# Interleaving each expert's down chunks with the last up chunks of the next step in an fp32 mixture-of-experts kernel

## Chip, cores and metric

One core of one Trainium2 chip runs the whole layer in one launch. The metric is device time in microseconds (us), the median of several executions.

## The reference, cut to what matters

One layer over 512 tokens of width 1024: a mixer (state-space part and differential attention), then a mixture of experts, then a gated projection and a norm. The experts are what the change touches:

```python
for each of 32 experts e, for the tokens xb routed to it (top 4 of 32 per token):
    hu   = xb @ w_up[e] + b_up[e]                  # 1024 x 2048, fp32
    gate = min(hu[..., ::2], 7);  up = clip(hu[..., 1::2], -7, 7)
    act  = (up + 1) * gate * sigmoid(1.702 * gate)
    y    = act @ w_down[e] + b_down[e]             # 1024 x 1024, fp32
    out[token] += y * gate_of(token, e)
```

Every expert's weights (8 MB up, 4 MB down) are read once from HBM.

## The kernel before

**Steps.** The experts are sorted by load and taken in pairs of steps. A step serves one expert. Its tokens sit in groups: FRONT has 64 rows; BACK_WIDE is a second group of 64 rows; BACK is one of 32 rows. A SMALL step has FRONT alone, a LARGE step FRONT and BACK_WIDE, a MIDDLE step FRONT and BACK. The first of a pair is, in order, MIDDLE, LARGE, SMALL, LARGE, SMALL and then eleven times MIDDLE; the second is always SMALL. Steps 0 to 9 are written out; steps 10 to 31 are a loop (L1390 closes it) over eleven MIDDLE-SMALL pairs.

**Chunks.** The up weights come in 8 chunks of 1 MB, called U0 to U7 here, the down weights in 4 chunks of 1 MB, D0 to D3. The buffer `ring` has one slot for each: 8 for U, 4 for D. On TensorE the tokens' activations are the stationary operand and the weights stream past, so FRONT uses tiles of 128 x 64 of the array (two at once, side by side) and BACK tiles of 128 x 32 (four at once). In an up chunk with two groups their order alternates with the chunk's number, F B then B F, so that neighbours share a tile shape; a down chunk runs F B B F.

**TensorE's order in step i** (`expert_step`, L1360): U0 to U3 of step i (`up_chunk`); `turn_a`, which transposes the activations of step i-1; U4 to U7; `turn_x`, which transposes the gathered tokens of step i+1; `down` of step i-1 (a small bias matmul on `down_hot`, then D0 to D3); `sum_idx`, small matmuls that find the token numbers of step i+2. Ahead of U0 of each step stands a bias matmul on `up_hot`. All chunks' matmuls have the line L1313, transposes L1291, `sum_idx` L1285.

**Who waits for whom.** `turn_x` and `turn_a` write PSUM banks 6 and 7. ScalarE copies them out (`copy_x` L902, `copy_a` L907) and raises `xT_ready` or `aT_ready`. `sum_idx`, which uses bank 6 too, and U0 wait for `copy_x`; `down` waits for `copy_a`. U0 also waits until VectorE has clamped the up results of the step before (L1784, L1785). `copy_y` (L916) takes the down result to the buffer `yg`, and GpSimd scatters it to HBM; the next `copy_y` waits until that scatter has landed. ScalarE's order in step i is `copy_a`, `copy_x`, sigmoid, `copy_y`.

**Loads.** All weights are issued from one queue, SyncE's, in order: U0 to U7 of step i (L497), each when TensorE has used the same slot in step i-1 (`up_used`), then D0 to D3 of step i-1 (L505), each when D of step i-2 has been used (`down_used`). So a slot is reloaded as soon as it is free, in the order in which chunks are used.

Of the kernel before, what the change touches and what calls it, by code (L numbers as in the profile page):

```python
# [55 lines left out]
def hybrid_ssd_diffattn_moe_ple_kernel(  # L56
# [4 lines left out]
    T, D = x.shape[1], x.shape[2]  # L61
    NT = T // P
    KD = D // P
# [38 lines left out]
    UP_CHUNKS, DOWN_CHUNKS = KD, KD // 2  # L102
# [3 lines left out]
    DOWN_SLOT = UP_CHUNKS  # L106
# [20 lines left out]
    with ctx:  # L127
        place = {}

        def sb(name, shape, dt=F32):  # L130
            place[name] = -(-nc.sbuf_base // 32) * 32
            return ctx.enter_context(nc.sbuf_tensor(name, shape, dt))

        def sem(name):
            return ctx.enter_context(nc.semaphore(name))


        ring = sb("ring", [P, SLOTS, SLOT])
# [169 lines left out]
        down_loaded = [sem(f"down_loaded{c}") for c in range(DOWN_CHUNKS)]  # L308
# [91 lines left out]
        down_used = sem("down_used")  # L400
# [57 lines left out]
        def _(sp):  # L458
# [37 lines left out]
            def load_up(e, k):  # L496
                sp.dma_start(ring[:, k, :], w_up[0, e, k * P:(k + 1) * P, :] if isinstance(e, int)  # L497
                             else w_up[0, bass.ds(e, 1), k * P:(k + 1) * P, :].rearrange("a p n -> (a p) n")
                             ).then_inc(up_loaded[k], 16)

            def load_down(e, c):
                rows = slice(c * 2 * P, (c + 1) * 2 * P)
                src = (w_down[0, e, rows, :] if isinstance(e, int)
                       else w_down[0, bass.ds(e, 1), rows, :].rearrange("a q n -> (a q) n"))
                sp.dma_start(ring[:, DOWN_SLOT + c, :].rearrange("p (f n) -> p f n", f=2),  # L505
                             src.rearrange("(f p) n -> p f n", p=P)).then_inc(down_loaded[c], 16)
# [38 lines left out]
            def expert_at(i):  # L545
                return sp.value_load(block_expert[0:1, i:i + 1] if isinstance(i, int) else block_expert[0:1, bass.ds(i, 1)],
                                     min_val=0, max_val=E - 1)

            def load_up_of(i):
                e = expert_at(i)  # L550
                for k in range(UP_CHUNKS):
                    sp.wait_ge(up_used, (i - 1) * UP_CHUNKS + k + 1)
                    load_up(e, k)

            def load_down_of(i):
                e = expert_at(i)
                for c in range(DOWN_CHUNKS):
                    sp.wait_ge(down_used, (i - 1) * DOWN_CHUNKS + c + 1)
                    load_down(e, c)
# [1 line left out]
            sp.wait_ge(experts_ready, 1)  # L561
            load_up_of(1)
            with sp.Fori(2, 2 * PEELED) as i:
                load_up_of(i)
                load_down_of(i - 1)
            sp.wait_ge(tables_ready, 1)
            with nc.allow_non_contiguous_dma(reason="gain by partition"):
                sp.dma_start(gple, g_ple.rearrange("o (k p) -> p (o k)", p=P)).then_inc(gain_loaded, 16)
            n = (sp.value_load(extra_count[0:1, 0:1], min_val=0, max_val=EXTRA) + PAIRS) * 2
            with sp.Fori(2 * PEELED, n) as i:  # L570
                load_up_of(i)
                load_down_of(i - 1)
            load_down_of(n - 1)


# [451 lines left out]
        def _(pe):  # L1027
# [54 lines left out]
            for k in range(KD):  # L1082
                for part, (w, h) in enumerate(((wdt_hi, h_hi), (wdt_lo, h_hi), (wdt_hi, h_lo))):
                    last = mm(ps[0:NH, 2, :], w[:, k, :], h[:, k, :], start=(k == 0 and part == 0), stop=(k == KD - 1 and part == 2))
# [4 lines left out]
            for j in range(NT):  # L1089
                last = nc.tensor.transpose(ps[:, 2, j * NH:(j + 1) * NH], dt_rows[:, j * P:(j + 1) * P], ident[0:NH, 0:NH])  # L1090
# [49 lines left out]
            g = G_QK  # L1140
# [11 lines left out]
            for c in range(NT):  # L1152
# [5 lines left out]
                for t in range(XT):  # L1158
                    last = nc.tensor.transpose(ps[:, 6 + c % 2, t * P:(t + 1) * P], zs[:, c, t * P:(t + 1) * P], ident[:])
# [57 lines left out]
            def project_mix(j, ks):  # L1217
                for c in range(4):
                    w = dense(OUT_SLOT + c)
                    for k in ks:  # L1220
                        last = mm(ps[:, 2 * (j % 2) + c // 2, (c % 2) * WCOL:(c % 2 + 1) * WCOL],  # L1221
                                  hT[:, k, j * P:(j + 1) * P], w[:, k, :], start=(k == 0 and c % 2 == 0),
                                  stop=(k == KD - 1), skip_group_check=True)
                return last
# [8 lines left out]
            for j in range(NT):  # L1233
# [3 lines left out]
                last = project_mix(j, range(XT if j == 0 else 0, KD))  # L1237
# [22 lines left out]
            for j in range(NT):  # L1260
                for k in range(2):
                    last = nc.tensor.transpose(ps[:, 2 + k, j * P:(j + 1) * P], p_rows[:, j, k * P:(k + 1) * P], ident[:])
            last.then_inc(p_turned, 1)
            pe.wait_ge(logit_rows_ready, 1)
            for j in range(NT):
                last = nc.tensor.transpose(ps[:, 1, j * E:(j + 1) * E], logit_rows[:, j * P:(j + 1) * P], ident[0:E, 0:E])
# [7 lines left out]
            last = mm(ps[:, 0, NT * E:(NT + 1) * E], ones[:], earlier[:, NT, :], start=True, stop=True)  # L1274
# [19 lines left out]
            def turn_x(i, groups):  # L1294
                pe.wait_ge(gathered[0], 16 * (i + 1))
                if len(groups) > 1:
                    pe.wait_ge(gathered[1], after_second(i))
                pe.wait_ge(idx_read, i + 1)
                if not is_static(i, 2):
                    pe.wait_ge(aT_ready, i - 1)  # L1300
                turn_rows_of(xg, groups, x_turned)
# [7 lines left out]
            def across(g, bank, stationary, moving, start=False, stop=False):  # L1309

                n = moving.shape[1] // g.parts
                for p in range(g.parts):
                    last = mm(ps[p * g.rows:(p + 1) * g.rows, bank, 0:n], stationary, moving[:, p * n:(p + 1) * n],  # L1313
                              start=start, stop=stop, skip_group_check=True)
                return last
# [5 lines left out]
            def aT_of(g, k):  # L1321
                b, p, c = k // (2 * g.parts), k // 2 % g.parts, k % 2
                at = g.at + (2 * b + c) * P + p * g.rows
                return aT[:, at:at + g.rows]

            def up_chunk(i, k, groups):
                if k == 0:
                    pe.wait_ge(xT_ready, i + 1)
                    pe.wait_ge(up_hot_ready, i + 1)
                    if is_static(i, 1):  # L1330
                        pe.wait_ge(bias_ready, 1)
                        pe.wait_ge(experts_ready, 1)
                    else:
                        pe.wait_ge(gate_clamped, i)
                        pe.wait_ge(up_clamped, i)
                    for g in groups:
                        for b in range(g.banks):
                            across(g, g.up + b, up_hot[:, 0:g.rows], bias_tab[:, b * g.parts * BANK:(b + 1) * g.parts * BANK], start=True)
                pe.wait_ge(up_loaded[k], 16 * (i + 1))
                for g in groups if k % 2 == 0 else groups[::-1]:  # L1340
                    for b in range(g.banks):
                        last = across(g, g.up + b, xT_of(g, k), ring[:, k, b * g.parts * BANK:(b + 1) * g.parts * BANK], stop=(k == KD - 1))
                last.then_inc(up_used, 1)

            def down(i, groups):
                pe.wait_ge(aT_ready, i + 1)
                pe.wait_ge(down_hot_ready, i + 1)
                if not is_static(i, 1):
                    pe.wait_ge(y_ready, i)
                for g in groups:  # L1350
                    across(g, g.down, down_hot[:, 0:g.rows], bias_tab[:, 2 * D:3 * D], start=True)
                for c in range(DOWN_CHUNKS):
                    pe.wait_ge(down_loaded[c], 16 * (i + 1))
                    for f in range(2):
                        for g in groups if f == 0 else groups[::-1]:
                            last = across(g, g.down, aT_of(g, 2 * c + f), ring[:, DOWN_SLOT + c, f * D:(f + 1) * D],
                                          stop=(c == DOWN_CHUNKS - 1 and f == 1))
                    last.then_inc(down_used, 1)

            def expert_step(i, groups, before, after):  # L1360
                if before is None:
                    sum_idx(i + 1, after)
                for k in range(KD // 2):
                    up_chunk(i, k, groups)
                if before is not None:
                    turn_a(i - 1, before)
                for k in range(KD // 2, KD):
                    up_chunk(i, k, groups)
                turn_x(i + 1, after)
                if before is not None:  # L1370
                    down(i - 1, before)
                sum_idx(i + 2, groups_of(i + 2) if isinstance(i, int) else groups)

            sum_idx(0, groups_of(0))
# [1 line left out]
            for j in range(NT):  # L1376
                last = nc.tensor.transpose(ps[0:2 * E, 1, j * P:(j + 1) * P], by_expert[:, j, :], ident[:])
# [726 lines left out]
```

## Time and profile before

| | us |
|---|---|
| median of 3 runs | 1440.34 |
| lowest to highest | 1438.43 to 1440.76 |
| the profiled execution: time | 1439.79 |
| its span, first to last instruction | 1438.0 |
| steps 0 to 31 on TensorE (from the first up chunk to the last down chunk) | 352.5 to 1356.1 |

Times inside the trace count from the start of the span; 1.8 us of the profiled execution's time lie outside it.

### The profile page before, as it was taken

How to read it: one execution, taken by the hardware profiler on the slowest of the kernel's cores; microseconds unless marked ns; L12 is line 12 of the kernel's file. 1: busy time of each engine (PE TensorE's matmuls, PEld its weight loads, DVE VectorE, ACT ScalarE, POOL GpSimd, SP SyncE). 2: the span in 40 equal slices, each digit the busy share in tenths (PEclk: the TensorE clock that was granted, in tenths of full speed). 3: DMA queues.
4: the chain of work that ended last, by engine and by line, in shares of the span. 5: the costliest groups of instructions: out<-in, count | busy, mean ns of one | idle time of the engine just before them, and what ended most of it. 6: DMA issues, size and time to landing. Idle time of an engine off the chain costs nothing.

```text
span 1438.0 us, 19622 instructions
## 1 busy us (share of the span) xinstructions
PE 1319.9 (92%) x7316; PEld 590.7 (41%) x7316; DVE 475.7 (33%) x1171; ACT 262.9 (18%) x427; POOL 101.7 (7%) x122
## 2 busy tenths in 40 slices
PE   4999986996999999979899999999999999999986
PEld 3877873883333333322222223223222223323365
DVE  5636668445932112112111112121111211211266
ACT  4242345330101001000000001000000100000345
POOL 1000000000000100001000000011000000100000
PEclk8999998997999999999999999999999999999998
DMA  7412232205999999999999999999999999999851
GB/s 206 146 59 88 118 124 70 62 30 191 372 383 385 418 415 416 417 408 417 417 417 417 416 417 418 417 418 417 416 415 416 416 419 415 417 413 414 306 232 59
DMA packets 108283, 460.72 MB, mean 320 GB/s; under 512 B 19040, under 2 KB 31992, under 8 KB 74992
## 3 DMA queue, kind: packets, MB, share of 16 engines
q1 hardware_dynamic: 101376, 442.81, 77.2%
q0 software_dynamic: 6720, 16.80, 3.0%
q8 instruction: 29, 0.48, 0.1%
q10 hardware_dynamic: 144, 0.52, 0.1%
q14 instruction: 14, 0.11, 0.0%
HBM read 449.99 MB, written 14.68 MB: 323 GB/s over the span
## 4 chain that ended last, share of the span: by engine, by line
PE 63%; DMA 21%; DVE 8%; SPq 4%; ACT 3%; issue 1%; POOL 0%; DVEq 0%; POOLq 0%; ACTq 0%
PE ps L1313 43%; DMA ring<-in_w_up_dram 19%; PE ps L1074 7%; PE ps L1221 4%; SPq L505 2%; PE ps L1291 2%; DMA ring<-in_w_down_dram 2%; SPq L497 2%; PE ps L1426 1%; DVE att_s L1683 1%; DVE in_lo L1501 1%; PE ps L1130 1%; DVE xres L2002 1%; PE ps L1041 1%; ACT in_hi L737 1%
## 5 line engine op out<-in xcount | busy, mean ns | idle before, releaser
L1313 PE MATMUL ps<-ring,qkT 128*64 128x512 f32 (+1 forms) x2944 | 587.1, 599 | 36.2 <-DMA ring<-in_w_up_dram 35.7
L1313 PEld LDWEIGHTS ps<-ring,qkT 128*64 128x64 f32 (+1 forms) x2944 | 163.4, 129 | 419.5 <-issue 332.6
L1313 PE MATMUL ps<-ring,xbcT 128*64 128x512 f32 (+1 forms) x1856 | 296.3, 510 | 3.7 <-DMA ring<-in_w_down_dram 3.7
L1784 DVE TENSOR_SCALAR qkT<-ps 128x512 f32<-128x512 f32 (+2 forms) x32 | 26.4, 825 | 512.7 <-PE ps L1313 512.7
L1313 PEld LDWEIGHTS ps<-ring,xbcT 128*64 128x64 f32 (+1 forms) x1856 | 90.9, 125 | 186.7 <-issue 163.9
L675 POOL DMA_INDIRECT y_rows<-zs,scatter_idx x46 | 46.6, 1012 | 871.4 <-ACT zs L916 450.1
L902 ACT ACTIVATE qkT<-ps 128x512 f32<-128x512 f32 (+2 forms) x33 | 23.3, 707 | 356.8 <-PE ps L1291 356.8
L1739 DVE TENSOR_REDUCE slot_tok<-ps 128x1 f32<-128x2 f32 (+1 forms) x34 | 5.5, 161 | 226.3 <-PE ps L1285 226.3
L907 ACT ACTIVATE xbcT<-ps 128x512 f32<-128x512 f32 (+2 forms) x32 | 22.5, 704 | 304.9 <-PE ps L1291 304.9
L665 POOL DMA_INDIRECT zs<-hn_rows,gather_idx x48 | 49.8, 1037 | 383.8 <-issue 349.8
L916 ACT ACTIVATE zs<-ps 128x512 f32<-128x512 f32 (+2 forms) x32 | 22.5, 704 | 272.0 <-PE ps L1313 264.0
L1221 PE MATMUL ps<-ring,hT 128*128 128x256 f32 x256 | 56.2, 379 | 0.3 <-ACT hT L856 0.3
L1074 PE MATMUL ps<-h_hi,in_hi 128*128 128x512 f32 x128 | 52.6, 411 | 3.2 <-DVE h_lo L1496 2.9
L1074 PE MATMUL ps<-h_hi,in_lo 128*128 128x512 f32 x128 | 51.2, 400 | 0.0
L1221 PEld LDWEIGHTS ps<-ring,hT 128*128 128x128 f32 x256 | 48.2, 190 | 6.8 <-ACT hT L856 0.5
L1074 PE MATMUL ps<-h_lo,in_hi 128*128 128x512 f32 x128 | 51.1, 399 | 0.0
L1733 DVE TENSOR_SCALAR vt<-slot_of,pos_tab 128x128 bf16<-128x128 bf16 x196 | 35.2, 251 | 0.1
L1501 DVE TENSOR_TENSOR in_lo<-ring,in_hi 128x2048 fp32r<-128x2048 f32 x12 | 27.3, 2291 | 19.3 <-ACT in_hi L737 14.8
L1426 PE MATMUL ps<-gate_hi,gT 128*128 128x512 f32 x96 | 27.5, 410 | 2.4 <-DVE gT L2018 2.4
L1074 PEld LDWEIGHTS ps<-h_hi,in_hi 128*128 128x128 f32 x128 | 25.0, 195 | 9.4 <-DVE h_lo L1496 3.3
L1291 PEld LDWEIGHTS ps<-ident,zs 128*128 128x128 f32 x166 | 18.1, 144 | 26.0 <-issue 26.0
L1794 DVE TENSOR_TENSOR qkT<-qkT 128x512 f32<-128x512 f32 (+2 forms) x32 | 26.4, 825 | 3.4 <-ACT qkT L897 1.0
(348 smaller groups left out, 1181.9 us busy)
## 6 DMA issues: line engine op xcount, KB each, us to landing
ring<-in_w_up_dram SPq DMA_DIRECT2D x256, 1024.0 KB, 20.5
ring<-in_w_down_dram SPq DMA_DIRECT2D x128, 1024.0 KB, 24.6
ring<-in_w_in_dram SPq DMA_DIRECT2D x12, 1024.0 KB, 10.4
ring<-y_rows SPq DMA_DIRECT2D x3, 2048.0 KB, 8.3
ring<-in_w_out_dram SPq DMA_DIRECT2D x4, 1024.0 KB, 12.4
ring<-in_w_ple_gate_dram SPq DMA_DIRECT2D x4, 1024.0 KB, 10.6
xres<-in_x_dram SPq DMA_DIRECT2D x4, 512.0 KB, 6.8
hn_rows<-work SPq DMA_DIRECT2D x4, 512.0 KB, 2.6
```

The costliest lines, as they stand in the source:

```text
L497: sp.dma_start(ring[:, k, :], w_up[0, e, k * P:(k + 1) * P, :] if isinstance(e, int) else w_up[0, bass.ds(e, 1), k * P:(k + 1) * P, :].rea ...
L505: sp.dma_start(ring[:, DOWN_SLOT + c, :].rearrange("p (f n) -> p f n", f=2), src.rearrange("(f p) n -> p f n", p=P)).then_inc(down_loaded[ ...
L665: nc.gpsimd.indirect_dma_start(xg[:, g.at:g.at + g.width], None, hn_rows.rearrange("t (a n) -> (t a) n", n=g.width), bass.IndirectOffsetOn ...
L675: nc.gpsimd.indirect_dma_start(y_rows.rearrange("t (a n) -> (t a) n", n=g.width), bass.IndirectOffsetOnAxis(ap=scatter_idx[2 if odd else q ...
L1074: last = mm(bank, stationary, moving, start=(k == 0 and part == 0), stop=(k == KD - 1 and part == 2))
L1221: last = mm(ps[:, 2 * (j % 2) + c // 2, (c % 2) * WCOL:(c % 2 + 1) * WCOL], hT[:, k, j * P:(j + 1) * P], w[:, k, :], start=(k == 0 and c % ...
L1291: last = nc.tensor.transpose(ps[:, 6 + q // 4, (q % 4) * P:(q % 4 + 1) * P], rows[:, q * P:(q + 1) * P], ident[:])
L1313: last = mm(ps[p * g.rows:(p + 1) * g.rows, bank, 0:n], stationary, moving[:, p * n:(p + 1) * n], start=start, stop=stop, skip_group_check ...
L1426: last = mm(ps[:, 2 * (j % 2) + h, :], x_part[:, k, :], w_part[:, f * D + h * BANK:f * D + (h + 1) * BANK], start=(k == 0 and part == 0), ...
L1501: v.tensor_tensor(in_lo[m % IN_PARTS][:], ring[:, m % IN_RING, :], in_hi[m % IN_PARTS][:], ALU.subtract).then_inc(in_lo_ready, 1)
L1733: ins = v.tensor_scalar(slot_hot[:, q, j, :], slots, pos_tab[:, j, bass.ds(i, 1)], None, ALU.is_equal)
L1784: v.tensor_scalar(gate, ps[:, 0:banks, 0:BANK:2], SWIGLU_LIMIT, None, ALU.min).then_inc(gate_clamped, 1)
```

## The change

The four down chunks of step i-1 no longer follow `turn_x` as a block. D0 is computed right after U4 of step i, D1 after U5, D2 after U6, D3 after U7; the down part's waits and its bias matmul (`down_start`) stand between U4 and D0. `turn_x` and `sum_idx` then follow D3 directly. The loads are issued in the same new order. Step 0 has no step before it; after the last step its own four down chunks still stand alone.

```diff
-            def load_up_of(i):
+            def load_up_of(i, before=None):
                 e = expert_at(i)
+                d = expert_at(before) if before is not None else None
                 for k in range(UP_CHUNKS):
                     sp.wait_ge(up_used, (i - 1) * UP_CHUNKS + k + 1)
                     load_up(e, k)
+                    if before is not None and k >= UP_CHUNKS - DOWN_CHUNKS:
+                        c = k - UP_CHUNKS + DOWN_CHUNKS
+                        sp.wait_ge(down_used, (before - 1) * DOWN_CHUNKS + c + 1)
+                        load_down(d, c)
...
             with sp.Fori(2, 2 * PEELED) as i:
-                load_up_of(i)
-                load_down_of(i - 1)
+                load_up_of(i, i - 1)
...
-            def down(i, groups):
+            def down_start(i, groups):
                 pe.wait_ge(aT_ready, i + 1)
                 pe.wait_ge(down_hot_ready, i + 1)
                 if not is_static(i, 1):
                     pe.wait_ge(y_ready, i)
                 for g in groups:
                     across(g, g.down, down_hot[:, 0:g.rows], bias_tab[:, 2 * D:3 * D], start=True)
+
+            def down_chunk(i, c, groups):
+                pe.wait_ge(down_loaded[c], 16 * (i + 1))
+                for f in range(2):
+                    for g in groups if f == 0 else groups[::-1]:
+                        last = across(g, g.down, aT_of(g, 2 * c + f), ring[:, DOWN_SLOT + c, f * D:(f + 1) * D],
+                                      stop=(c == DOWN_CHUNKS - 1 and f == 1))
+                last.then_inc(down_used, 1)
...
                 for k in range(KD // 2, KD):
                     up_chunk(i, k, groups)
+                    if before is not None:
+                        if k == KD // 2:
+                            down_start(i - 1, before)
+                        down_chunk(i - 1, k - KD // 2, before)
                 turn_x(i + 1, after)
-                if before is not None:
-                    down(i - 1, before)
                 sum_idx(i + 2, groups_of(i + 2) if isinstance(i, int) else groups)
```

The loop's loads change in the same way, and `down` becomes `down_start` and four `down_chunk`.

## Rows read from the trace of the kernel before

**Rows 1.** Windows: the stretch's length, busy time of each engine, TensorE's clock, DMA share, GB/s.
```profile
826.38:889.84 63.46, 60.76 (x372) 18.83 (x373) 11.20 (x37) 5.48 (x8) 6.16 (x6) 1.00 1.02 417
424.00:444.00 20.00, 20.00 (x102) 6.86 (x100) 5.41 (x10) 2.25 (x3) 0.00 (x0) 1.00 0.90 313
1333.00:1340.00 7.00, 7.00 (x62) 2.38 (x58) 2.67 (x4) 1.33 (x2) 0.00 (x0) 1.00 0.41 132
...
588.00:647.00 59.00, 49.59 (x240) 15.05 (x238) 9.61 (x36) 5.37 (x9) 6.17 (x6) 1.00 1.02 410
```

**Rows 2.** Timeline of TensorE, one pair of the loop: start, us, [idle before <-releaser].
```profile
828.25 0.88 PE L1291 MATMUL ps<-ident,zs 128*128 128x128 f32 x6
829.06 0.63 PE L1313 MATMUL ps<-work,down_hot 96*64 96x512 bf16 x6
829.62 11.69 PE L1313 MATMUL ps<-ring,xbcT 128*64 128x512 f32 x96
841.25 0.26 PE L1285 MATMUL ps<-val_tab,vt 128*128 x4
...
842.31 11.10 PE L1313 MATMUL ps<-ring,qkT 128*64 128x512 f32 x64
853.34 0.66 PE L1291 MATMUL ps<-ident,qkT 128*128 128x128 f32 x4
...
873.49 7.03 PE L1313 MATMUL ps<-ring,qkT 128*64 128x512 f32 x32
880.46 0.87 PE L1291 MATMUL ps<-ident,qkT 128*128 128x128 f32 x6
...
887.35 1.94 PE L1313 MATMUL ps<-ring,qkT 128*64 128x512 f32 x8 [0.55 <-DMA ring<-in_w_up_dram]
889.84 1.94 PE L1313 MATMUL ps<-ring,qkT 128*64 128x512 f32 x8 [0.56 <-DMA ring<-in_w_up_dram]
```

**Rows 3.** Timeline of TensorE, end of step 0, the one step without a down part.
```profile
375.29 0.66 PE L1291 MATMUL ps<-ident,zs 128*128 128x128 f32 x4
376.73 0.34 PE L1285 MATMUL ps<-val_tab,vt 128*128 128x3 bf16 x8 [0.78 <-ACT qkT L902]
```

**Rows 4.** Timeline of TensorE, step 6, a LARGE one: U0 to U3, then the transposes.
```profile
521.21 13.90 PE L1313 MATMUL ps<-ring,qkT 128*64 128x512 f32 x64
535.04 0.66 PE L1291 MATMUL ps<-ident,qkT 128*128 128x128 f32 x4
```

**Rows 5.** Lines L1285, L1390, L1339, 839 to 841 us: sequencer instructions, ns min/median/max, first and last start.
```profile
L1285 PEldq FUSED_REGOPS  x4: 46/46/46, 839.5 to 839.8; - x4
L1390 PEldq COMPARE_BRANCH  x1: 207/207/207, 840.1 to 840.1; - x1
L1339 PEldq ALU_OP  x1: 36/36/36, 840.7 to 840.7; - x1
```

**Rows 6.** Timeline of VectorE, the second clamp of a MIDDLE step.
```profile
865.95 0.95 DVE L1785 TENSOR_SCALAR qkT<-ps 128x768 f32<-128x768 f32 x1
```

**Rows 7.** Timeline of TensorE, end of step 9 and start of the loop.
```profile
644.86 1.94 PE L1313 MATMUL ps<-ring,xbcT 128*64 128x512 f32 x8 [1.02 <-DMA ring<-in_w_down_dram]
...
647.80 11.10 PE L1313 MATMUL ps<-ring,qkT 128*64 128x512 f32 x64
```

**Rows 8.** Timeline of TensorE, end of step 31 (its U7, then what follows D of step 30).
```profile
1331.95 1.94 PE L1313 MATMUL ps<-ring,qkT 128*64 128x512 f32 x8 [0.54 <-DMA ring<-in_w_up_dram]
...
1346.82 0.26 PE L1285 MATMUL ps<-val_tab,vt 128*128 x4
1347.51 0.66 PE L1291 MATMUL ps<-ident,qkT 128*128 128x128 f32 x4 [0.44 <-DVE slot_row L1741]
1348.93 0.41 PE L1313 MATMUL ps<-work,down_hot 96*64 96x512 bf16 x2 [0.76 <-ACT xbcT L907]
```

**Rows 9.** Timeline of ScalarE, the last two copies of down results.
```profile
1347.09 0.81 ACT L916 ACTIVATE zs<-ps 128x768 f32<-128x768 f32 x1 [11.03 <-PE ps L1313]
...
1356.82 0.60 ACT L916 ACTIVATE zs<-ps 128x512 f32<-128x512 f32 x1 [8.02 <-DMA y_rows<-zs,scatter_idx]
```

More of the change, by code:

```diff
@@ L570, in _ @@
             with sp.Fori(2 * PEELED, n) as i:
-                load_up_of(i)
-                load_down_of(i - 1)
+                load_up_of(i, i - 1)
             load_down_of(n - 1)
@@ L1351, in down @@
                     across(g, g.down, down_hot[:, 0:g.rows], bias_tab[:, 2 * D:3 * D], start=True)
-                for c in range(DOWN_CHUNKS):
[L1353 to L1358, printed above, removed]
+            def down_chunk(i, c, groups):
[5 more added lines that the diff above has]
+                last.then_inc(down_used, 1)
+            def down(i, groups):
+                down_start(i, groups)
+                for c in range(DOWN_CHUNKS):
+                    down_chunk(i, c, groups)
             def expert_step(i, groups, before, after):
```

## The prediction

> **What bounds the kernel now.** I read the slices of the page first, then windows, then TensorE's timeline pair by pair, then the chain of waits at the end.
>
> The windows say that the transfers set the pace of the loop: a MIDDLE-SMALL pair takes 63.46 us with the DMA engines busy throughout (share 1.02, 417 GB/s) [rows 1]. The timeline shows how near TensorE is to being the limit. From `turn_x` at 828.25 to `turn_a` at 880.46 it runs 52.21 us without a wait; only at the end of the SMALL step does it wait for up chunks, which then come every 2.49 us [rows 2]. Without waits the pair is 52.21, plus `turn_a` of the MIDDLE activations (0.81, as 828.25 to 829.06), plus U4 to U7 of the SMALL step (6.97, as 873.49 to 880.46): **60.0 us**. TensorE has 3.46 us to spare per pair, and that number decides this case.
>
> Ahead of the loop TensorE is the later one until about 588 us; between 588 and 647 it idles 59.0 - 49.6 = 9.4 us [rows 1], and at 644.86 the last chunk of step 9 starts when its load lands [rows 7]. So the loop starts from a state set by the transfers.
>
> **What the change leaves alone.** The same chunks, matmuls, loads and bytes. Load order and order of use stay the same as each other, and a slot is again reloaded twelve chunks ahead of its use, so the saturated stream has nothing to gain. SyncE reads the down expert's number ahead of U0 now, not ahead of D0: it moves, and is not added. What the new order smooths is a run of twelve heavy and twelve light chunks, but the ring already absorbs that run: DMA share stays 1.02 through the pair.
>
> **What it adds: the copy after `turn_x`.** Before, `down` stood between `turn_x` and `sum_idx`, and its 7 to 12 us hid `copy_x`. Now `sum_idx` and U0 wait for that copy with nothing between. Step 0 shows this order in the old kernel: 0.78 us of idle before `sum_idx`, released by ScalarE's L902 [rows 3]. That copy was 512 wide (0.60 us, like the one at 1356.82); one of 768 takes 0.81 [rows 9], so I put 0.99 for it. Per pair one of each: **+1.77 us**. Nothing covers it: the next step's chunks all need it. The same pattern with `copy_a` costs 0.76 at the very end [rows 8], which confirms the size. In the new order `copy_a` itself is covered by U4 (1.74 us or more against 0.99), and the clamps (0.96 + 0.95, ending about 2 us after U7 [rows 6]) by D3, `turn_x` and `copy_x` (1.74 + 0.6 + 0.78).
>
> **More changes of tile shape.** Two groups of 64 rows make a LARGE chunk of 13.83 / 4 = 3.46 us [rows 4], twice the SMALL chunk of 1.74. BACK has half the columns, so F and B should be 1.74 + 0.87 = 2.61. A MIDDLE up chunk takes 11.03 / 4 = 2.76 with one change of shape, a MIDDLE down chunk 11.63 / 4 = 2.91 with two [rows 2]. Both give 0.15 us per change. U4 to U7 of a MIDDLE step were F B, B F, F B, B F: four changes. With F-only down chunks between them there are eight. A SMALL step with MIDDLE down chunks keeps its number. Per pair **+0.6 us**. The Trainium skill ("TensorEngine Tiling (Array Packing)", Tiling Modes) says that changing the tiling mode drains TensorE, which speaks against this order; the trace agrees with 0.15 us a change, and the sum is the same by either. Alternating between U's and D's PSUM banks I cost at nothing: a LARGE chunk alternates banks at the plain 1.73 per group [rows 4].
>
> **The sequencer loses its lead.** This is the term I am least sure of. In program order the register work of `sum_idx`, the branch that closes the loop and the waits of U0 follow the down block. The rows show them executed from 839.5 to 840.7 us, while the `sum_idx` they belong to starts at 841.25 [rows 2, 5]: hidden, because the sequencer was far ahead with D's matmuls queued. In the new order it stops at the wait for `copy_x` with an empty queue, and then walks those 1.2 us while TensorE has only `sum_idx` (0.2 us) to do. At the end of the loop body that exposes about 1.05 us, at the boundary inside it, with no branch (840.0 to 840.4 is absent), about 0.45: **+1.5 us** per pair. Bounds: nothing, if the queue hides it after all, and 2.2 us if nothing overlaps. I take the middle, which is what the rows add up to. The Trainium skill ("Advanced Engine Details and Errata", Control Flow Timing) puts a compare-and-branch at about 108 ns, where this trace has 207 ns; by the page the estimate for eleven pairs would be 1.1 us smaller.
>
> **The sum.** A pair on TensorE: 60.0 + 1.77 + 0.6 + 1.5 = **63.9 us**, against the transfers' 63.46. The slack of 3.46 is spent and TensorE becomes the bound, by 0.4 us a pair.
>
> - Ahead of the loop: about 0.8 to 1.2 us more at each of eight step boundaries (no register work there, the steps are written out), some 7 us, which the 9.4 us of idle between 588 and 647 take up. D3 of step 8 is then last in step 9 and lands as before, near 644.9.
> - Loop start: 644.86 + 1.74 (D3) + 0.81 (`turn_x`) + 0.99 (copy) + 1.05 (sequencer) + 1.06 (`sum_idx` and bias, 841.25 to 842.31) = 650.5, against 647.8 [rows 7].
> - Eleven pairs: 650.5 + 11 x 63.9 = 1353.4. The last boundary's 3.9 us (0.81 + 0.99 + 1.05 + 1.06) lie behind D3 of step 30, so D3 ends at 1349.5, against 1346.82 [rows 8]: +2.7. The transfers alone would allow 1331.95 + 4 x 2.5 + 2.9 = 1344.9.
> - The end: before, the last `copy_y` starts 10.0 us after D3 of step 30 (1356.82; it waits for the scatter of the result copied at 1347.09 [rows 9]). In the new order `copy_y` of step 30 comes only after `turn_x`, `copy_x` and the sigmoid (0.6 + 0.78 + 0.6), 1.7 us later than now relative to D3, and so does the scatter; the transposes of step 31 wait longer too, for the same sigmoid. I take +2.0.
>
> Together +4.7 us: 1439.8 + 4.7 = 1444.5. The profiled execution is 0.55 us under the median of the three runs, so I say **1445 us**.
>
> **Rivals.**
> - *The transfers stay the bound.* If the pair costs TensorE 63.46 or less (sequencer walk under about 1.1 us a pair, or hidden), D3 of step 30 ends at 1344.9, 1.9 earlier, and the end gives 2.0 back: +0.1, **1440 us**. For it: the margin is 0.4 us out of 64. Against it: 1.77 and 0.6 leave only 1.1, and the rows have more than that to place.
> - *A better fed stream; faster.* Between 424 and 444 us, while a LARGE step holds eight chunks of 3.46 us, the stream moves 313 instead of 417 GB/s: 20 x (1 - 313/417) = 5.0 us lost; at 1333 to 1340 it is nearly dry, waiting for down slots [rows 1]. Alternating heavy and light chunks could fill the first gap, and everything behind it would come up to 5 us earlier: **1435 us**. It decides if step 3's loads are complete earlier than now and the pair stays under 63.46. Against it: U0 to U3 are still four LARGE chunks in a row, TensorE reaches them 1.3 us later, and at the end the down loads of step 31 still wait for the down chunks of step 30. I expect 0 to 2 us from it and count 0.
> - *The sequencer walk in full, 2.2 us.* Pair 64.6, +1.1 against the transfers, eleven times: 650.5 + 0.5 + 11 x 64.6 - 4.1 = 1357.5 for D3, +10.7, and the end: **1452 us**.
>
> **How the numbers follow.** A measurement of this kernel tells about 0.2% (2.9 us) from no change. TensorE as the bound, up to the full walk: 0.64, of which the forecast is the likelier half. Transfers stay the bound: 0.29. Faster: 0.07. The forecast's own range is 1443 to 1452. The whole range: from 1438, which takes in the second case with 2 us of gain at the LARGE steps, to 1455, the full walk with some waits on loads left in the first pairs. Slower 0.64, same 0.29, faster 0.07.
>
> **What would show it.** Right: pairs of about 63.9 us with no or few waits of L1313 on DMA, and a DMA share below 1.02; 0.8 to 1.0 us of idle before `sum_idx` in every step, released by L902; another 0.5 to 1 us before the bias matmul with no releaser (issue); MIDDLE stretches of U and D alternating at 4.7 to 4.8 us per U-D pair. Wrong: pairs still at 63.4 with waits on DMA left (the walk is hidden), or a loop that starts before 647 us (the stream gained). A new wait on `aT_ready` between U4 and D0 would be a cost I left out.

## The result, and the profile after

| | before | after |
|---|---|---|
| median (us) | 1439.38 (1436.92 to 1440.76, 4 runs) | **1459.57** (1457.83 to 1466.67, 4 runs) |
| profiled execution (us) | 1439.79 | 1460.57 |
| its span (us), mean granted clock | 1438.0, 0.972 | 1458.7, 0.961 |

The ratio is 1.0155, 95% interval [1.0135, 1.0175]: 1.5% slower. The direction was forecast (slower, 0.64), the size was not: 1445 with a range of 1438 to 1455.

In the kernel after, the lines up to the changed block lie three higher and those behind it eleven (L1752 was L1741): chunks are L1316 (L1313 before), transposes L1294, `sum_idx` L1288, `copy_x` L905, `copy_a` L910, `copy_y` L919. Its expert part starts 2.89 us earlier in this execution (step 0's first up chunk at 349.61, before 352.50), from spread in the part ahead of the experts, which the change does not touch. To compare a time of after with one of before, 2.89 is added to it.

First the page's own chain of the work that ended last, kernel after, shares by engine. TensorE holds 81% of it; before it was 63%, with 21% for DMA. The bound has moved, as forecast.

```profile
PE 81%; DVE 8%; ACT 4%; DMA 3%; issue 2%; SPq 1%; POOL 0%; DVEq 0%; ACTq 0%; POOLq 0%
```

Then the windows of the kernel after: first pair, the four that follow, the longest one, and two short stretches (columns as in [rows 1]; PEclk is the third from the right).

```profile
646.63:712.57 65.94, 61.74 (x373) 19.53 (x374) 11.12 (x38) 5.25 (x8) 5.09 (x5) 1.00 1.02 416
712.57:777.87 65.30, 62.80 (x372) 20.09 (x373) 11.12 (x37) 5.25 (x8) 6.11 (x6) 0.97 1.02 417
777.87:843.11 65.24, 62.74 (x372) 20.09 (x373) 11.17 (x38) 5.25 (x8) 6.12 (x6) 0.97 1.02 417
843.11:908.30 65.19, 62.69 (x372) 20.05 (x373) 11.20 (x38) 5.25 (x8) 6.14 (x6) 0.97 1.02 417
908.30:972.01 63.71, 61.18 (x372) 19.82 (x373) 11.37 (x38) 5.25 (x8) 6.13 (x6) 1.00 1.02 417
...
1102.61:1169.40 66.79, 64.28 (x373) 20.27 (x373) 11.19 (x38) 5.25 (x8) 6.12 (x6) 0.95 0.99 401
...
778.20:781.50 3.30, 3.30 (x14) 0.88 (x12) 1.80 (x12) 0.00 (x0) 2.28 (x3) 0.50 1.01 410
781.60:791.00 9.40, 9.40 (x60) 2.38 (x56) 0.25 (x1) 0.00 (x0) 0.69 (x1) 1.00 1.02 415
```

One pair, 908.30 to 972.01, takes 63.71 us at a clock of 1.00: the forecast's pair of 63.9. Its neighbours do the same work with the same idle time and take 65.2 to 65.3 at a mean clock of 0.97. The two short rows say why: from 778.20 to 781.50 TensorE runs at 0.50, the lower of its two levels (1.2 instead of 2.4 GHz), and from 781.60 on at 1.00 again.

The trace's records of the granted clock place these falls. Nine of the ten boundaries that lie between two loop pairs have one behind them (at 713.3, 778.1, 843.0, 972.7, 1037.6, 1102.4, 1170.7, 1235.5 and 1300.4 us); each lasts some 3.4 us, the one at 1102.4 twice that. None follows the boundary at 908.3. One more, again twice as long, comes at 1365.2, in the last step. Before, the clock does not fall between 354 and 1374.9 us, so the whole loop ran at the upper level.

Now TensorE's timeline of the kernel after: entry into the loop, a boundary with a fall, one without, and the end.

```profile
641.60 1.94 PE L1316 MATMUL ps<-ring,xbcT 128*64 128x512 f32 x8 [0.98 <-DMA ring<-in_w_down_dram]
...
645.34 0.24 PE L1288 MATMUL ps<-val_tab,vt 128*128 128x3 bf16 x4 [0.99 <-ACT qkT L905]
646.63 0.95 PE L1316 MATMUL ps<-work,up_hot 96*64 96x512 bf16 x8 [1.05 <-issue]
647.51 11.10 PE L1316 MATMUL ps<-ring,qkT 128*64 128x512 f32 x64
...
774.83 0.87 PE L1294 MATMUL ps<-ident,zs 128*128 128x128 f32 x6
776.79 0.55 PE L1288 MATMUL ps<-val_tab,vt 128*128 x4 [1.09 <-ACT qkT L905]
777.87 1.38 PE L1316 MATMUL ps<-work,up_hot 96*64 96x512 bf16 x8 [0.54 <-issue]
779.18 12.26 PE L1316 MATMUL ps<-ring,qkT 128*64 128x512 f32 x64
...
905.25 0.87 PE L1294 MATMUL ps<-ident,zs 128*128 128x128 f32 x6
907.21 0.56 PE L1288 MATMUL ps<-val_tab,vt 128*128 x4 [1.09 <-ACT qkT L905]
908.30 0.95 PE L1316 MATMUL ps<-work,up_hot 96*64 96x512 bf16 x8 [0.53 <-issue]
909.18 11.10 PE L1316 MATMUL ps<-ring,qkT 128*64 128x512 f32 x64
...
1362.23 0.88 PE L1294 MATMUL ps<-ident,zs 128*128 128x128 f32 x6
1364.20 0.55 PE L1288 MATMUL ps<-val_tab,vt 128*128 x4 [1.09 <-ACT qkT L905]
1365.58 1.12 PE L1294 MATMUL ps<-ident,qkT 128*128 128x128 f32 x4 [0.83 <-DVE slot_row L1752]
1367.45 0.64 PE L1316 MATMUL ps<-work,down_hot 96*64 96x512 bf16 x2 [0.76 <-ACT xbcT L910]
1367.88 9.12 PE L1316 MATMUL ps<-ring,xbcT 128*64 128x512 f32 x32
```

The boundary is as the prediction drew it: `turn_x`, 1.09 us of idle for `copy_x`, `sum_idx`, 0.54 us without a releaser, the bias. The idle is the same at 776.79 and at 907.21. What differs lies behind it: the bias takes 1.38 instead of 0.95 us, and U0 to U3 take 12.26 instead of 11.10. That is 1.59 us a fall, where the idle itself (1.09 + 0.54) is 1.63. In [rows 2] the same U0 to U3 took 11.10.

ScalarE's timeline, kernel after, the last `copy_y`, which answers to the second of [rows 9]: it waits for TensorE now, no longer for the scatter.

```profile
1377.14 0.60 ACT L919 ACTIVATE zs<-ps 128x512 f32<-128x512 f32 x1 [9.81 <-PE ps L1316]
```

The waits of TensorE in the loop, 700 to 1330 us, kernel after (total, times, longest). Waits on weights are all but gone; before, the same stretch had 24.9 us of waits on up loads, 35 of them.

```profile
PE ps L1288 <- ACT qkT L905: 18.9, 19, 1.1
PE ps L1316 <- issue: 5.4, 10, 0.6
PE ps L1316 <- DMA ring<-in_w_down_dram: 1.6, 2, 1.3
```

### The profile page after: what moved, and what is told of

Its sections match the earlier page's. It is cut to its first block, busy times and chain, and to the rows that moved or that the text cites. A ratio compares the mean times of both kernels' runs of the same rounds, so it can differ in the third digit from the quotient of the medians.

```text
span 1458.7 us, 19622 instructions
## 1 busy us (share of the span) xinstructions
PE 1337.4 (92%) x7316; PEld 608.2 (42%) x7316; DVE 474.4 (33%) x1171; ACT 259.1 (18%) x427; POOL 102.9 (7%) x122
## 4 chain that ended last, share of the span: by engine, by line
PE 81%; DVE 8%; ACT 4%; DMA 3%; issue 2%; SPq 1%; POOL 0%; DVEq 0%; ACTq 0%; POOLq 0%
PE ps L1316 59%; PE ps L1077 7%; PE ps L1224 4%; DMA ring<-in_w_down_dram 3%; PE ps L1294 3%; ACT qkT L905 1%; PE ps L1437 1%; PE ps L1288 1%; SPq L497 1%; DVE att_s L1694 1%; DVE in_lo L1512 1%; DVE xres L2013 1%; PE ps L1197 1%; ACT in_hi L740 1%; PE ps L1044 1%
## 5 line engine op out<-in xcount | busy, mean ns | idle before, releaser
L1316 PE MATMUL ps<-ring,qkT 128*64 128x512 f32 (+1 forms) x2944 | 607.4, 609 | 1.7 <-DMA ring<-in_w_up_dram 1.7
L1316 PEld LDWEIGHTS ps<-ring,qkT 128*64 128x64 f32 (+1 forms) x2944 | 176.1, 132 | 378.9 <-issue 371.4
L1316 PE MATMUL ps<-ring,xbcT 128*64 128x512 f32 (+1 forms) x1856 | 313.6, 513 | 4.5 <-DMA ring<-in_w_down_dram 4.5
L1316 PEld LDWEIGHTS ps<-ring,xbcT 128*64 128x64 f32 (+1 forms) x1856 | 91.6, 126 | 192.9 <-issue 171.2
L905 ACT ACTIVATE qkT<-ps 128x512 f32<-128x512 f32 (+2 forms) x33 | 23.3, 707 | 624.9 <-PE ps L1294 624.9
L910 ACT ACTIVATE xbcT<-ps 128x512 f32<-128x512 f32 (+2 forms) x32 | 22.5, 704 | 326.3 <-PE ps L1294 326.3
L1288 PE MATMUL ps<-val_tab,vt 128*128 (+1 forms) x196 | 16.6, 170 | 34.3 <-ACT qkT L905 30.6
L1316 PE MATMUL ps<-work,up_hot 96*64 96x512 bf16 (+1 forms) x184 | 28.2, 441 | 6.9 <-issue 6.4
L1288 PEld LDWEIGHTS ps<-val_tab,vt 128*128 128x128 bf16 x196 | 12.0, 96 | 44.0 <-issue 37.8
L1294 PEld LDWEIGHTS ps<-ident,zs 128*128 128x128 f32 x166 | 18.1, 143 | 26.0 <-issue 25.9
```

The lines of the kernel that those rows point to most:

```text
L905: nc.scalar.activation(xT[:, 0:w], turned[:, 0:w], ACT.Copy).then_inc(xT_ready, 1)
L1288: last = mm(ps[:, 6, 3 * q:3 * q + 3], slot_hot[:, q, j, :], val_tab[:, j, bass.ds(i, 1), :].rearrange("p c q -> p (c q)"), start=(j == 0) ...
L1294: last = nc.tensor.transpose(ps[:, 6 + q // 4, (q % 4) * P:(q % 4 + 1) * P], rows[:, q * P:(q + 1) * P], ident[:])
```

## The experiments

The theory: the interleaving costs little; the idle boundary behind `turn_x` costs twice, once by its length and once by the clock that falls behind it. The rivals: the interleaved order itself (changes of tile shape, banks, loads) makes the loss; or the idle time alone does, and the clock is a side show. Kernels that were timed in rounds shared one chip with the kernel before (1438.5 us, 16 runs).

### E1: interleaved, but `turn_x` ahead of D3

```diff
                     if before is not None:
                         if k == KD // 2:
                             down_start(i - 1, before)
+                        if k == KD - 1:
+                            turn_x(i + 1, after)
                         down_chunk(i - 1, k - KD // 2, before)
-                turn_x(i + 1, after)
+                if before is None:
+                    turn_x(i + 1, after)
```

> The interleaved kernel with one move: turn_x stands between U7 and D3, so that the copy behind it and the sequencer's walk run under D3. Theory (the boundary behind turn_x is the whole cost: its idle time, and the fall of TensorE's clock to half that the trace of after shows for 3.41 us behind nine of the ten boundaries between the loop's pairs): no idle before sum_idx, clock 1.00 throughout the loop, a pair of TensorE work of 60.0 + 0.6 = 60.6 us, under the transfers' 63.46; so pairs of 63.4 us with waits on loads, and a total of 1436 to 1440 us. Rival (the interleaving itself costs: more changes of tile shape, U and D alternating): the cost stays, 1455 to 1460 us.

Measured: **1435.33 us** (1433.03 to 1437.3, 11 runs), ratio to before 0.9981 [0.9972, 0.999]: 0.2% under before, with an interval just clear of 1, and slightly under the 1436 to 1440 expected. TensorE's timeline of E1, end of a loop pair; chunks are L1316 here too:

```profile
831.36 1.89 PE L1316 MATMUL ps<-ring,qkT 128*64 128x512 f32 x8
833.17 0.87 PE L1294 MATMUL ps<-ident,zs 128*128 128x128 f32 x6
833.98 3.09 PE L1316 MATMUL ps<-ring,xbcT 128*64 128x512 f32 x24
837.00 0.25 PE L1288 MATMUL ps<-val_tab,vt 128*128 x4
837.18 0.95 PE L1316 MATMUL ps<-work,up_hot 96*64 96x512 bf16 x8
```

D3's 3.02 us hide the copy, and the sequencer walks to the bias while D3 runs (the loop's branch executes at 835.8 us): no idle of either kind is left. The windows of E1, one loop pair and the LARGE step that answers to the second of [rows 1]:

```profile
773.77:837.18 63.41, 61.37 (x375) 18.41 (x372) 11.09 (x37) 5.48 (x8) 6.14 (x6) 1.00 1.02 417
...
424.00:444.00 20.00, 20.00 (x102) 6.92 (x98) 4.27 (x4) 2.25 (x3) 0.60 (x1) 1.00 0.95 342
```

The pair is the transfers' 63.41 again, against 63.46 before. The gain lies elsewhere. In this execution step 0 starts 1.24 us earlier than before and the loop's first bias 2.93 us earlier (643.98, before 646.91): 1.7 us won ahead of the loop. There the stream of the LARGE step moves 342 GB/s instead of 313, worth 20 x (342 - 313) / 417 = 1.4 us by estimate: the "better fed stream" exists. Another 1.4 us comes in the second loop pair (63.42, before 64.78); the transfers run at 418 GB/s there in both kernels, and what gives it was not traced. Together it is about 3 us. In the kernel after the LARGE step is better fed too (338 GB/s from 421.11 to 441.11, the same stretch counted from step 0), but its loop starts 2.6 us later than before, counted from step 0's bias matmul (298.56, before 295.95), where E1, with `turn_x` in its other place, starts it 1.7 us earlier (294.26).

### E2: the kernel after, its loop boundary filled

```diff
                 turn_x(i + 1, after)
+                if not isinstance(i, int) and after is MIDDLE:
+                    for q in range(5):
+                        mm(ps[:, 3, 0:256], ident[:], xres[:, 0, 0:256], start=True, stop=True)
                 sum_idx(i + 2, groups_of(i + 2) if isinstance(i, int) else groups)
```

The five matmuls write a PSUM bank that the loop doesn't use, and nothing reads it. All waits stay.

> The interleaved kernel with five matmuls of 128 x 256 (about 0.43 us each, into a PSUM bank that the loop does not use, read by nobody) behind turn_x at the boundary that closes the loop, where TensorE stood idle for some 2.2 us; every wait is still there. Theory (idle lets the clock fall, and the fall is 16 of the 20 us): clock 1.00 through the loop, pairs of 63.7 us like the one pair of after without a fall, total 1441 to 1445 us. Rival (the waits and the sequencer's walk are the cost, the clock only goes with them): pairs of 65.3 us or more, total 1459 us or more.

Measured: **1444.72 us** (1442.16 to 1444.99, 5 runs), ratio 1.0039 [1.0024, 1.0054]. TensorE's timeline of E2 at the boundary (L1385 is the filler, two records to a matmul):

```profile
775.05 0.87 PE L1294 MATMUL ps<-ident,zs 128*128 128x128 f32 x6
775.76 2.32 PE L1385 MATMUL ps<-xres,ident 128*128 128x256 f32 x10
777.92 0.24 PE L1288 MATMUL ps<-val_tab,vt 128*128 x4
778.13 0.95 PE L1316 MATMUL ps<-work,up_hot 96*64 96x512 bf16 x8
```

And its window of one pair:

```profile
778.13:841.82 63.69, 62.81 (x385) 21.43 (x383) 11.39 (x37) 5.25 (x8) 6.11 (x6) 1.00 1.02 417
```

The boundary is no shorter: from `turn_x` to the bias 3.08 us (775.05 to 778.13), in the kernel after 3.04 (774.83 to 777.87). TensorE merely spends it on work that nobody needs. Yet the clock stays at 1.00 behind all ten boundaries and the pair takes 63.69, like the one pair of the kernel after without a fall (63.71). The difference of the medians, 1459.57 - 1444.72 = **14.9 us**, is the clock's share; by the two ratios to before, 1.0155 and 1.0039, it would be 16.7. Counted from step 0's bias matmul in the two profiled executions it is 15.8 us at the end of D3 of step 30 and 18.3 at the end of step 31, so the share is about 15 to 18. What is left against E1, 1444.72 - 1435.33 = 9.4 us, is what the waits and the walk cost there, and the loop's pairs are the smaller part of it: counted in the same way, 4.5 us lie ahead of the loop, 2.5 in its first ten pairs and 1.8 in the last pair and the end. The rival that takes the clock for a side show is out.

### E3: the block order of before, `turn_x` last

```diff
-                turn_x(i + 1, after)
                 if before is not None:
                     down(i - 1, before)
+                turn_x(i + 1, after)
                 sum_idx(i + 2, groups_of(i + 2) if isinstance(i, int) else groups)
```

Nothing is interleaved, and the loads come in the order of before.

> The kernel before, its down chunks in one block, its loads unchanged; only turn_x is moved behind the block, directly ahead of sum_idx. Theory (the boundary is the cost, not the interleaving): idle of 0.8 to 1.1 us before sum_idx and of 0.5 us before the bias matmul as in after, the clock falls at the loop's end, pairs of 60.0 + 1.77 + 1.5 + 1.6 = 64.9 us, total 1452 to 1460 us. Rival (the interleaving costs): 63.3 us of work fit under the transfers, total 1439 to 1442 us.

Measured: **1458.77 us** (1457.91 to 1459.31, 4 runs), ratio 1.0144 [1.0127, 1.016]: the whole loss, without the interleaving. TensorE's timeline of E3 at a boundary (chunks are L1313 here):

```profile
776.17 0.88 PE L1291 MATMUL ps<-ident,zs 128*128 128x128 f32 x6
778.14 0.56 PE L1285 MATMUL ps<-val_tab,vt 128*128 x4 [1.09 <-ACT qkT L902]
779.23 1.17 PE L1313 MATMUL ps<-work,up_hot 96*64 96x512 bf16 x8 [0.54 <-issue]
780.33 12.50 PE L1313 MATMUL ps<-ring,qkT 128*64 128x512 f32 x64
```

Its windows, a pair without and a pair with a fall:

```profile
715.50:779.23 63.73, 60.91 (x373) 20.08 (x374) 11.28 (x38) 5.25 (x8) 6.12 (x6) 1.00 1.02 417
779.23:844.02 64.79, 62.29 (x372) 20.45 (x373) 11.20 (x38) 5.25 (x8) 6.12 (x6) 0.97 1.02 418
```

The same 1.09 and 0.54 us of idle, and U0 to U3 at 12.50 us behind them; the clock falls behind nine of the ten boundaries here too. The rival that blames the interleaved order for the loss is out. The order is not free, though: E3's pairs with a fall are 0.4 to 0.6 us shorter than those of the kernel after (64.79 against 65.2 to 65.3), about what the changes of tile shape cost there, and its loop starts 1.8 us later, counted from step 0's bias matmul (300.33 against 298.56). In the total the two nearly cancel.

### E4: the order of TensorE of before, the loads of after

The edit is the SyncE part of the change alone (`load_up_of(i, i - 1)` in both loops); TensorE keeps its block of four down chunks.

> The kernel before on TensorE, with the new order of the loads alone. Theory: the order of the loads is harmless only while it is the order of use; here U7 lands three loads (7.5 us) later than before relative to the stream where TensorE waits for it, at the end of the SMALL step, and D0 to D3 behind it are already there; the heavy down block then starts later. TensorE's spare time of 3.46 us a pair does not cover it: slower than before, 1445 to 1475 us, with waits on up loads of several us in one piece. Rival (the load order alone makes the difference that was measured, up or down): 1455 to 1460 us with the waits spread as before.

Measured in one run: 1453.75 us, beside 1438.5 of before. With D0 to D2 loaded ahead of U7, TensorE now waits over 3 us in one piece for an up chunk, mostly U7. TensorE's timeline of E4, two such chunks (L1316 here):

```profile
706.74 3.38 PE L1316 MATMUL ps<-ring,qkT 128*64 128x512 f32 x8 [3.39 <-DMA ring<-in_w_up_dram]
...
775.32 3.68 PE L1316 MATMUL ps<-ring,qkT 128*64 128x512 f32 x8 [3.10 <-DMA ring<-in_w_up_dram]
```

The chunk behind the wait takes 3.38 us, not the 1.94 of [rows 2]: the clock falls there too (mean 0.66 over 706 to 711). So a wait on a transfer can bring the fall as well as a wait on a copy. It does not always: between 700 and 1330 us there are six waits of more than 3 us, and behind one of them (3.09 us, at 902.16) the chunk takes its 1.94; a wait of 2.11 us at 1156.19 is followed by a fall, those of 1.50 to 1.65 by none. The order of the loads and the order of use belong together.

### E5: the kernel after with a short filler

E2 with `range(2)` in place of `range(5)`: some 0.9 us of work, which covers the wait for the copy but not the walk.

> As the run with the filler, but two matmuls of 128 x 256 instead of five behind turn_x at the boundary that closes the loop (0.9 us of work, into the same unused bank, read by nobody): they cover the wait for the copy and leave the sequencer's walk of 0.5 to 0.6 us idle. Theory (the fall comes of the idle stretch as a whole, about 2.2 us; boundaries inside the loop, with 0.9 us before sum_idx, never fell): no fall or few, total 1441 to 1448 us. Rival (the walk at the loop's end, the idle with no releaser, is what lets the clock fall by itself): falls behind nine or ten boundaries as in after, total 1456 to 1462 us.

Measured in one run: 1446.62 us, beside 1437.97 of before. TensorE's timeline of E5:

```profile
777.07 1.03 PE L1385 MATMUL ps<-xres,ident 128*128 128x256 f32 x4
778.33 0.55 PE L1288 MATMUL ps<-val_tab,vt 128*128 x4 [0.23 <-ACT qkT L905]
779.46 0.95 PE L1316 MATMUL ps<-work,up_hot 96*64 96x512 bf16 x8 [0.58 <-issue]
```

And its window over eight pairs:

```profile
779.46:1290.00 510.54, 497.35 (x3018) 163.87 (x3020) 91.35 (x304) 42.00 (x64) 49.32 (x49) 1.00 1.02 417
```

The walk's 0.58 us are still there, and the clock is 1.00 throughout, behind all ten boundaries: the idle of the walk, with 0.23 us ahead of it, does not bring the fall. Nor does a wait for a copy alone where it is shorter: the boundary inside the kernel after's loop body idles 0.88 us before `sum_idx`, with no idle behind it, and never shows one. Single waits in the loop that are longer than 1.09 us brought none either, here one of before and one of E1, each with the chunk behind it at its usual length:

```profile
884.86 1.94 PE L1313 MATMUL ps<-ring,qkT 128*64 128x512 f32 x8 [1.43 <-DMA ring<-in_w_up_dram]
...
701.60 3.09 PE L1316 MATMUL ps<-ring,xbcT 128*64 128x512 f32 x24 [1.50 <-DMA ring<-in_w_down_dram]
```

That speaks for the two stretches together as the cause, but does not prove it: the wait of 1.09 us without the walk behind it was not run.

## Why the prediction was wrong, point by point

**The step that failed.** It is the term "The sequencer loses its lead" together with "The copy after `turn_x`", as "The sum" adds them: idle time at the boundary was priced at its length (1.77 + 1.5 us a pair), and all other durations were carried over at full clock, 60.0 us of them from [rows 2]. Each idle stretch was found, and its length nearly met. What was left out, put at nothing without a word, is that the two, one right behind the other, let the granted clock fall to its lower level. Nine falls in the loop cost 1.59, 1.53, 1.48, 1.63, 1.55, 3.08, 1.61, 1.60 and 1.54 us (each pair less 63.71; the last from its 62.20 us up to `turn_x`, less 60.66 in the pair from 908.30), together 15.6 us. The prediction had a row at which this idle could be seen, [rows 3], but that single wait of 0.78 us was followed by no fall, and nor were the single waits on loads in the loop of before, up to 1.43 us long. None of them had a second stretch right behind it like the new boundary.

The Trainium skill ("TensorE: Matmul & The Clock Gate", A second HAM failure mode: psum-queue depth-cycling) tells of a kernel in which TensorE idled briefly but often between groups of matmuls, so that the clock went back and forth between its two levels and each return was paid for in throughput. This trace agrees: no single gap at the boundary is longer than 1.09 us, and the clock fell behind nine of ten; the idling here comes of a copy and the walk of the sequencer. It was a rule that spoke against this change, and the prediction did not weigh it.

**The terms, one by one** (times of after with 2.89 added):

| term | predicted | measured |
|---|---|---|
| wait for `copy_x`, loop end / inside | 0.99 / 0.78 | 1.09 / 0.88 |
| more changes of shape, a pair | 0.6 | 0.42 (726.71 to 745.37, less 0.24 of bias, against 4 x (2.757 + 1.743)) |
| sequencer walk, a pair | 1.5 | 1.2 (from `sum_idx` to the bias 1.08 and 0.61, before 0.18 and 0.29) |
| pair, no fall | 63.9 | 63.71 |
| U0 of the loop starts | 650.5 | 650.40 |
| pair as it mostly was | 63.9 | 65.2 to 65.3 |
| D3 of step 30 ends | 1349.5 | 1365.1 |
| from there to the last `copy_y` | 12.0 | 14.9 |

Up to the pair without a fall every term is within 0.3 us. The 15.6 us between 1349.5 and 1365.1 are the nine falls; the first pair's surplus (65.94, 2.2 over) and the eleven times 0.19 us that a pair was forecast too long cancel. The first pair was long before, too: 66.27 (646.91 to 713.18).

**The end.** It was 2.9 us more than forecast, for the same cause. The fall at 1365.2 covers `turn_a` (1.12 instead of 0.66 us, [rows 8]) and part of D of step 31 (1367.88 to 1376.93, 9.05 instead of 6.97): 2.5 of the 2.9. In E2, where the clock does not fall there, the last `copy_y` starts 12.39 us after D3 of step 30 (1348.24 to 1360.63), near the 12.0 forecast. That agreement is luck in part: the forecast ran over the scatter, and in E2 as in the kernel after this `copy_y` waits for TensorE.

**The whole.** In the two profiled executions, against before: D3 of step 30 +18.3 (1365.1 - 1346.82), the end +4.9 (14.9 - 10.0), the earlier start -2.9: +20.3 of the 20.8 us between them (1460.57 - 1439.79).

**What was right.** The bound passes from the transfers to TensorE, `copy_x` becomes a wait in every step, and the walk of the sequencer shows as idle without a releaser. One sign did not come as named: the DMA share was to lie below 1.02, but it stays at 1.02 and 417 GB/s from 646.63 to 1037.35 us, and from there to 1300.03 it is 1.01 and 405. The other rule of the Trainium skill, that changing the tiling mode drains TensorE ("TensorEngine Tiling (Array Packing)", Tiling Modes), was rightly given little weight: four more changes cost 0.42 us a pair.

**The rivals.** The third, the walk in full, came nearest in time (1452) and was wrong in its mechanism: the walk was shorter than forecast. The first needed a pair of 63.46 or less and got 63.71. The second, the better fed stream, was counted at 0, with 0 to 2 us expected of it; E1 is about 3 us faster where the boundary is mended, of which 1.7 us, ahead of the loop, can be put down to it.

**Open.** Why the boundary at 908.30 brought no fall, with the same idle as the nine others, and why two falls were twice as long, was not settled. The entry into the loop says the same: there TensorE idles 0.99 and 1.05 us (the rows at 645.34 and 646.63), and in this execution no fall follows; in E2, with 0.99 and 1.05 us at the same place, one follows at 650.2 (U0 to U3 take 12.74 us there), and one in E5. So idle of this length can bring the fall, and does mostly, but the lengths alone do not decide it.

## What to carry to other kernels

Before moving a transpose whose copy feeds the next matmuls, look for what stands between the two on TensorE: one down chunk of 3 us was enough cover (E1), none cost 1.7% (E1 to after). Price idle stretches close together, on a TensorE that has been busy throughout, at their length plus the time at the lower clock that may follow, here 1.6 us for 1.6 us of idle, and read the granted clock stretch by stretch before trusting a duration from a stretch at full clock. Where idle cannot be removed, work that nobody reads can be cheaper than idleness: E2 won some 15 us with it.

## What the runs showed of the hardware

- Idle stretches of 1.09 and 0.54 us, with 0.55 us of small matmuls between, were followed by some 3.4 us at half clock, at nine of ten boundaries, in the kernel after and in E3; a fall cost 1.6 us in the kernel after. With the first stretch cut to 0.23 us the clock stayed at 1.00 behind all ten (E5). Single waits of 1.43 us (before) and 1.50 us (E1) were followed by no fall.
- A wait of 3.1 to 3.4 us on a load mostly brought the fall as well (E4: behind five of six such waits the chunk took 3.38 to 3.68 us instead of 1.94).
- The branch that closes the loop took 207 to 208 ns (median of ten) on TensorE's sequencer, before and after; its first execution took longer, 241 ns before and 248 after.
